# Light places turned two by two, six multiply-adds moved, three scatters and the reload of h cut into left and right columns

## The diff under test

Five parts. (1) The light places are gathered and turned in pairs, 5 with 7, 9 with 11 and 14 with 15: the first place's token numbers fill partitions 0 to 63, the second's 64 to 127, one gather brings both, eight transposes of 128 by 128 turn them, and the second place's product reads columns 64 to 127 of the shared strips. The row and column buffers are counted anew. (2) The scatters of places 10, 12 and 13 become two each, for columns 0 to 511 and 512 to 1023; each half waits for the same half of the place before if that was split, and a whole scatter waits for both. (3) The reload of h is eight transfers: the left columns of all tiles behind the left scatters, the right ones behind the right. (4) Six of the 80 multiply-adds leave the stage ahead of the attention for the mix of layer 0, their `w_ada` strips loaded behind the first expert weights, and those weights are asked for ahead of them; the others are dealt out otherwise by PLACES. (5) `w_out` has a semaphore for each part and its second part is asked for four strips earlier; the first mix product is in two halves, the first one earlier; a few semaphores are shared, and in the first stage one turn and one set of rows change their order.

```diff
 LASTS = (14, 15)
-SCATTERS = [E // 2 - sum(e % 2 == j for e in LASTS) for j in range(2)]
+SPLIT = (10, 12, 13)
+NS = len(SPLIT)
+SCATTERS = [E // 2 - sum(e % 2 == j for e in LASTS + SPLIT) for j in range(2)]
+FIRST_OF = {7: 5, 11: 9, 15: 14}
+TURNED = [e for e in range(E) if e not in FIRST_OF]
+NT = len(TURNED)
...
-        PLACES = [5, 15] + [3, 3, 2] * 6 + [3, 2, 2, 2, 2, 1] + [0] * 3
+        PLACES = [5, 9] + [2, 3, 3] * 6 + [2, 2, 3, 2, 2, 1] + [0] * 3 + [6]
+        BESIDE_MIX = len(PLACES) - 1
+        BEHIND_EXPERTS = sum(PLACES[:BESIDE_MIX])
         assert sum(PLACES) == NPC * KD
...
-        WO_AT = [5 * KD, 8 * KD]
+        WO_AT = [5 * KD, 8 * KD - 4]
...
+        def turns(l, e):
+
+            return l * NT + sum(q <= e for q in TURNED)
+
+        def gathers(l, e):
+
+            g = TURNED.index(e)
+            return l * len(range(g % 4, NT, 4)) + g // 4 + 1
+
+        def row_buf(e):
+
+            return TURNED.index(e) % 4
+
+        def col_buf(e):
+
+            return FIRST_OF.get(e, e) % 2
...
+                if n == BEHIND_EXPERTS:
+
+                    sp.wait_ge(proj_ready, len(PROJ))
+                    load_expert(0, 0, 0)
+                    load_expert(0, 1, 1, parts="ud")
                 load_ada(n)
-
-            sp.wait_ge(proj_ready, len(PROJ))
-            load_expert(0, 0, 0)
-            load_expert(0, 1, 1, parts="ud")
...
                 for j in range(2):
                     sp.wait_ge(y_out[j], 16 * SCATTERS[j] * (l + 1))
-                for t in range(T):
-                    sp.dma_start(h[:, t, :], h_dram[l][t * P:(t + 1) * P, :]).then_inc(h_in[t], 16)
+                for a in range(2):
+                    sp.wait_ge(side_out[a], 16 * NS * (l + 1))
+                    cols = slice(a * 512, (a + 1) * 512)
+                    for t in range(T):
+                        sp.dma_start(h[:, t, cols], h_dram[l][t * P:(t + 1) * P, cols]).then_inc(h_in[t], 16)
                 if l == 0:
 
                     for t in range(T):
-                        sp.wait_ge(h_in[t], 16 * 2)
+                        sp.wait_ge(h_in[t], 16 * 3)
                     for e in range(FIXED):
...
                 def scatter(e):
                     pool.wait_ge(y_ready, HEAD + l * E + e + 1)
-                    if e:
-
+                    if e - 1 in SPLIT:
+                        for a in range(2):
+                            pool.wait_ge(side_out[a], 16 * (NS * l + SPLIT.index(e - 1) + 1))
+                    elif e:
...
+                def scatter_side(e, a):
+
+                    n = SPLIT.index(e)
+                    if a == 0:
+                        pool.wait_ge(y_ready, HEAD + l * E + e + 1)
+                    if e - 1 in SPLIT:
+                        pool.wait_ge(side_out[a], 16 * (NS * l + n))
+                    else:
+                        pool.wait_ge(y_out[(e - 1) % 2], 16 * (l * SCATTERS[(e - 1) % 2] + (e - 1) // 2 + 1))
+                    at = side_i[:, a * NS + n:a * NS + n + 1]
+                    src = yrow[:, e % 2, a * 512:(a + 1) * 512]
+                    pool.indirect_dma_start(
+                        out=h_dram[l].rearrange("s (a d) -> (s a) d", a=2),
+                        out_offset=bass.IndirectOffsetOnAxis(at, 0), in_=src, in_offset=None,
+                        bounds_check=2 * SEQ - 1, oob_is_err=False, compute_op=ALU.add).then_inc(side_out[a], 16)
+
                 for e in range(E):
                     for i in range(TABLES):
                         if e == TABLE[i][0]:
                             pool.wait_ge(table_ready, l * TABLES + i + 1)
-                    if e >= 4:
-
-                        pool.wait_ge(xT_banked, l * E + e - 3)
-                    rows = H64 if e in HALF else P
-                    pool.indirect_dma_start(
-                        out=xg[0:rows, e % 4, :], out_offset=None, in_=xhat_dram[l],
-                        in_offset=bass.IndirectOffsetOnAxis(tok_i[0:rows, e:e + 1], 0),
-                        bounds_check=SEQ - 1, oob_is_err=False).then_inc(xg_in[e % 4], 16)
-                    if e >= 4:
+                    if e not in FIRST_OF:
+                        if e >= 4:
+
+                            pool.wait_ge(xT_banked, turns(l, e) - 4)
+                        pool.indirect_dma_start(
+                            out=xg[:, row_buf(e), :], out_offset=None, in_=xhat_dram[l],
+                            in_offset=bass.IndirectOffsetOnAxis(tok_i[:, e:e + 1], 0),
+                            bounds_check=SEQ - 1, oob_is_err=False).then_inc(xg_in[row_buf(e)], 16)
+                    if 4 <= e < SPLIT[0] + 4:
                         scatter(e - 4)
-                for e in range(E - 4, E):
-                    if e not in LASTS:
+                for e in range(SPLIT[0], LASTS[0]):
+                    if e in SPLIT:
+                        scatter_side(e, 0)
+                        scatter_side(e, 1)
+                    else:
                         scatter(e)
                 for j in range(2):
                     pool.wait_ge(y_out[j], 16 * SCATTERS[j] * (l + 1))
+                    pool.wait_ge(side_out[j], 16 * NS * (l + 1))
...
+                    for n in place_totals(BESIDE_MIX):
+                        ada_out(n)
...
+            for n in place_macs(BESIDE_MIX):
+                ada_mul(n)
             norm(1, 0)
             norm(1, 1)
             mix_in(2, 0)
...
-                dve.tensor_copy(tok_i[:, e0:e0 + n], tokf[:, 0:n]).then_inc(table_ready, 1)
+                link(dve.tensor_copy(tok_i[:, e0:e0 + n], tokf[:, 0:n]))
+                if half:
+                    for a in range(2):
+                        dve.tensor_scalar(side_i[:, a * NS:a * NS + 1], tokf[:, 2:3], 2.0, float(a),
+                                          ALU.mult, ALU.add)
+                        dve.tensor_scalar(side_i[:, a * NS + 1:(a + 1) * NS], tokf[:, 4:6], 2.0, float(a),
+                                          ALU.mult, ALU.add)
+                for e in TABLE[3 + half]:
+                    if e in FIRST_OF:
+                        ins = dve.tensor_copy(tok_i[H64:P, FIRST_OF[e]:FIRST_OF[e] + 1],
+                                              tokf[H64:P, e - e0:e - e0 + 1])
+                ins.then_inc(table_ready, 1)
...
-                    n = H64 if is_half(e, j) else P
+                    dve.wait_ge(xT_banked, turns(l, e))
                     for k in range(KD // 2, KD):
-                        ins = dve.tensor_scalar(xgT[:, j % 2, k, 0:n], turned_ps(e)[:, k * P:k * P + n],
+                        ins = dve.tensor_scalar(xgT[:, col_buf(e), k, :], turned_ps(e)[:, k * P:(k + 1) * P],
                                                 scl[:, 2 * l + 1, k:k + 1], modc[:, 2 * l + 1, 0, k:k + 1],
                                                 ALU.mult, ALU.add)
                     ins.then_inc(xT_dve, 1)
...
-                    if e not in LASTS and l * E + e >= 2:
-
+                    if e - 2 in SPLIT and e not in LASTS:
+                        for a in range(2):
+                            dve.wait_ge(side_out[a], 16 * (l * NS + SPLIT.index(e - 2) + 1))
+                    elif l and e < 2:
+                        for a in range(2):
+                            dve.wait_ge(side_out[a], 16 * l * NS)
+                    elif e not in LASTS and e >= 2:
                         dve.wait_ge(y_out[j % 2], 16 * (l * SCATTERS[j % 2] + 2 * i + j // 2))
...
-            for t in range(T):
+            for t in range(T - 1):
                 first_turn(t)
             first_strips(0)
+            first_turn(T - 1)
             first_cols(0)
...
                 if t == 0 and a == 0:
-                    pe.wait_ge(wout_in, 32)
-                    pe.wait_ge(proj_dve, len(PROJ) - act_before[-1])
-                if a == 0:
+                    pe.wait_ge(wout_in[qs[0] // 4], 16)
+                    m = len(PROJ) - 2 + qs[0] // 4
+                    pe.wait_ge(proj_dve, m + 1 - act_before[m + 1])
+                if a == 0 and qs[0] == 0:
...
+                if u == ATT_U - 2:
+                    mix_half(0, 0, range(0, 4))
                 if u:
                     turn_prob(u - 1)
                 for n in unit_places(u, 0, place_totals):
                     ada_total(n)
                 for m in BESIDE[u][0]:
                     project(m)
-                if u >= ATT_U - 2:
+                if u == ATT_U - 2:
+                    mix_half(0, 0, range(4, 8))
+                elif u > ATT_U - 2:
                     mix_half(u - ATT_U + 2, 0)
                 if u:
                     attend(u - 1)
...
             def expert_loop(l):
                 def turn_in(e, j, i):
 
-                    pe.wait_ge(xg_in[j % 4], 16 * (l * (E // 4) + i + 1))
-
-                    if not isinstance(e, int) or l * E + e > 1:
-                        done = l * E if isinstance(e, int) and e == 1 else l * E + e
+                    pe.wait_ge(xg_in[row_buf(e)], 16 * gathers(l, e))
+
```

(62 more changed lines are left out.)

2 lines of the change are left out of this document (removed).

## The computation

```python
def reference(x, c, w_ada, ...):                 # x (1, 512, 1024) f32
    cond = silu(c); h = x
    for layer in range(2):
        mod = cond @ w_ada[layer] + b_ada[layer]  # 6 pieces of 1024
        sh1, sc1, g1, sh2, sc2, g2 = split(mod, 6)
        u = rms_norm(h, norm_mix[layer]) * (1 + sc1) + sh1
        if layer == 0:                            # projection, windowed attention, short conv, w_out
            q, k, v, bg, cg, xv = split(u @ w_in)
            mix = concat([attention(q, k, v), bg * conv3(cg * xv)]) @ w_out
        else:
            mix = multiscale_pool_mixer(u, w_pool, pool_scale)
        h = h + g1 * mix
        u = rms_norm(h, norm_ffn[layer]) * (1 + sc2) + sh2
        # 16 experts in 4 groups; each token goes to 2 experts of its best group
        for e in range(16):
            hid = silu(u @ w_gate[e]) * (u @ w_up[e])            # 1024 -> 256
            out = out + gates[:, e] * (hid @ w_down[e])          # 256 -> 1024
        h = h + g2 * out
    return rms_norm(h, norm_final)
```

## The kernel as it stood

| what | value |
|---|---|
| median of three runs (lowest, highest) | 678.96 us (678.09, 681.13) |
| the profiled execution's own time / its span | 677.81 us / 676.0 us |
| PE, DVE, ACT, POOL busy in the span | 93%, 52%, 25%, 14% |
| 100 to 150 us (projection): PE, DVE busy | 50.00, 42.54 of 50 us |
| 150 to 200 us (attention): PE, DVE busy | 47.24, 48.60 of 50 us |
| 215 to 230 us (mix of layer 0): PE, DVE busy; DMA | 15.00, 2.65 of 15 us; 0.83 |
| 550 to 600 us (experts of layer 1): PE, DVE busy; DMA | 50.00, 15.15 of 50 us; 1.01 |
| 660 to 676 us (the end): PE, DVE busy; granted clock | 4.72, 9.29 of 16 us; 0.71 |

### Its profile

One profiled execution on the slowest core, in us unless ns is written; L12 is line 12 of the kernel. 1 busy time (PEld: TensorE's weight loads), 2 busy tenths in 40 slices (PEclk: granted clock), 3 DMA queues, 4 the chain that ended last, 5 costly groups with the idle time before them and its releaser, 6 DMA issues. The chain is left out here.

```text
span 676.0 us, 8218 instructions
## 1 busy us (share of the span) xinstructions
PE 628.7 (93%) x2801; PEld 322.8 (48%) x2801; DVE 352.5 (52%) x712; ACT 171.4 (25%) x437; POOL 97.0 (14%) x85
## 2 busy tenths in 40 slices
PE   4899989999899996899999999989699999999993
PEld 2455434444444453455554545368345455454541
DVE  4216598799997336955422331264785432233225
ACT  5100322333323322212211221242421221122113
POOL 0020001000000014122312331000112131233110
PEclk9999999999999999999999999999899999999997
DMA  8999988987989516699999999386779999999836
GB/s 318 361 365 394 383 314 305 326 297 249 321 303 395 200 63 220 243 400 362 348 331 348 346 318 307 103 297 243 252 263 407 364 353 332 362 331 327 292 64 249
DMA packets 68567, 203.75 MB, mean 301 GB/s; under 512 B 9633, under 2 KB 18965, under 8 KB 68524
## 3 DMA queue, kind: packets, MB, share of 16 engines
q1 hardware_dynamic: 58836, 183.63, 73.6%
q0 software_dynamic: 9040, 18.87, 11.6%
q10 hardware_dynamic: 648, 0.71, 0.3%
HBM read 189.90 MB, written 23.11 MB: 315 GB/s over the span
## 5 line engine op out<-in xcount | busy, mean ns | idle before, releaser
L1893 PE MATMUL ps<-ring,work 128*128 128x512 f32 x288 | 128.0, 595 | 0.6 <-DMA ring<-in_w_up_dram 0.5
L964 DVE SCALAR_TENSOR_TENSOR acc<-adaw,cond,acc 128x1024 f32<-128x1024 f32 x70 | 89.8, 1284 | 9.5 <-DMA adaw<-in_w_ada_dram 7.7
L1716 PE MATMUL psY<-xu,ring 128*128 128x512 f32 x192 | 86.9, 606 | 0.0
L1893 PEld LDWEIGHTS ps<-ring,work 128*128 128x128 f32 x288 | 53.9, 190 | 66.6 <-issue 66.6
L1415 DVE TENSOR_TENSOR work<-work,ps 128x256 f32<-128x256 f32 (+1 forms) x32 | 11.9, 371 | 130.7 <-ACT work L869 100.8
L869 ACT ACTIVATE work<-ps 128x256 f32<-128x256 f32 (+1 forms) x32 | 11.0, 344 | 227.5 <-PE ps L1893 165.4
L1929 PE MATMUL psY<-ring,work 128*128 128x512 f32 x144 | 65.2, 596 | 0.0
L1716 PEld LDWEIGHTS psY<-xu,ring 128*128 128x128 f32 x192 | 36.0, 193 | 44.6 <-issue 44.5
L628 POOL DMA_INDIRECT h_dram<-work x20 | 33.2, 1661 | 148.5 <-DMA h_dram<-work 82.3
L862 ACT ACTIVATE work<-psA,modc,scl 128x128 f32<-128x128 f32 (+1 forms) x120 | 42.5, 434 | 40.1 <-PE psA L1868 40.1
L1448 DVE SCALAR_TENSOR_TENSOR work<-psY,work,gbc 128x512 f32<-128x512 f32 x40 | 28.2, 746 | 36.8 <-PE psY L1929 36.8
(11 more groups left out here) (271 smaller groups left out, 745.4 us busy)
## 6 DMA issues: line engine op xcount, KB each, us to landing
adaw<-in_w_ada_dram SPq DMA_DIRECT2D x84, 512.0 KB, 5.1
ring<-in_w_gate_dram SPq DMA_DIRECT2D x48, 512.0 KB, 9.2
ring<-in_w_up_dram SPq DMA_DIRECT2D x48, 512.0 KB, 16.7
ring<-in_w_down_dram SPq DMA_DIRECT2D x48, 512.0 KB, 11.9
xu<-in_w_gate_dram SPq DMA_DIRECT2D x16, 512.0 KB, 8.9
xu<-in_w_up_dram SPq DMA_DIRECT2D x16, 512.0 KB, 15.7
xu<-in_w_down_dram SPq DMA_DIRECT2D x16, 512.0 KB, 15.1
work<-in_w_ada_dram SPq DMA_DIRECT2D x12, 512.0 KB, 10.0
```

What stands on the lines that cost most here:

```text
L964: dve.scalar_tensor_tensor(total, adaw[:, n % ABUF, :], cond[:, k:k + 1], total if k else brow[:, :], ALU.mult, ALU.add).then_inc(mac_step, 1)
L1716: ins = pe.matmul(bank, wt, uT[:, k, :], start=(k == 0), stop=(k == KD - 1))
L1893: ins = pe.matmul(gu_ps[j % 2][:, :].rearrange("p (a f) -> p a f", a=2), xgT[:, j % 2, k, :], w_gu(j % 4)[:, :, k, :], start=(k == 0), sto ...
```

## Forecast, written ahead of the run

Expert stages were taken as bound by TensorE with DMA nearly full, layer ends by transfers; 6.7 + 5 + 4 - 1.5 (overlap) + 0.5 = 14.7 us off 679.0 gives 664.3, predicted as 664.5, between 659.5 and 671.5 us.

## On the chip

The edit saved 0.94% of the run time.

The kernel after took 672.12 us (median of six executions, 670.77 to 672.98) and the kernel before, run with it, 678.46 us (676.12 to 681.13). The ratio is 0.9906, with a 95% interval of 0.9881 to 0.9932: 6.3 us faster, and not 14.5 us. The profiled execution took 670.77 us, with a span of 669.0 us.

What follows compares the result with a forecast made beforehand.

Steps and rivals of the forecast that it cites:

- the part at the layer ends: End of each layer: split scatters and reload of h by halves save about 5 us in layer 1, about 4 in layer 0.
- The scatters in halves: End of layer 1: a half lands some 5 us after issue, 13 right near 654.5 us instead of 658.2.
- The reload in columns: End of layer 1: left reload runs meanwhile, the right one is half as large, saving 1 to 2 us more.
- The turns: Expert stages: pairing light places removes 48 transposes, about 6.7 us in all, on the path while the weights keep up.
- The multiply-adds and the first stage: Ahead of the experts: six multiply-adds move to where VectorE idles; TensorE already almost full, so no more than 0.5 us.

## Review

### Why the prediction was wrong

It forecast 664.5 us, a gain of 14.5, and the kernel took 672.1, a gain of 6.3, just outside the stated 659.5 to 671.5 us. The direction held; the sum did not. The main cause is that the part at the layer ends (three scatters in halves, the reload of h in columns), to which more than half of the sum was given (5 + 4 us), gave nothing. With the scatters whole again and h reloaded in whole tiles the kernel took 669.4 us, a ratio of 0.9888 to the kernel before, and the changed kernel has 0.9906: the part is worth -1.2 us with an uncertainty of about 2.5. Measured gains came from two other parts: the paired turns, 4.3 us instead of 6.7, and the stage ahead of the experts, 3.6 us net instead of 0.5, each uncertain by 2.5 us too. The three add up to 6.7 us, near the 6.3 of the whole change. That the total missed its range by only 0.6 us is partly luck, since the term that was too small made up for 3 us of the two that were too large.

**The scatters in halves.** The prediction let the left half of place 12 go at 641.7 and the right half of place 13 land near 654.5, 12.8 us later, where whole scatters had taken 16.6 us. The halves did what it said: 12.6 us, the last half landing 4.9 to 5.0 us after its issue. The failed step is the whole that it compared them with. In the kernel before, the scatter of place 12 held the next one up for 9.9 us in layer 0 and 9.3 in layer 1. With whole scatters but all the rest of the change it was 7.3 and 7.4 us, and the last whole one landed 5.8 to 6.0 us after its issue, where it had been 6.2 and 7.3. So from the issue of place 12 to the last landing whole scatters need 13.1 to 13.3 us in the new schedule, and the halves save 0.4 to 0.8 us and not 3.7. The end of layer 1 did become 3.2 us shorter (from TensorE's adds of places 14 and 15 to the end 22.2 us before, 19.0 after), but it is 19.0 us with whole scatters too. What shortened the whole scatter of place 12 was read from the traces and not tried alone: beside it the expert weights moved 1.15 MB in layer 0 and 0.56 MB in layer 1 before, and 0.2 MB in the new schedule, where they were through earlier. Traffic is not all of it, for the scatter of place 13 in layer 1 had no weights beside it in either kernel and took 7.3 us before and 6.0 after; that part stays open. Two halves in place of one whole also need a second issue of 1.5 us: with place 10 split, place 11 went out 11.3 to 11.7 us after place 10's first issue, with it whole 9.9 to 10.2 us. What 12 and 13 gain by the split is spent there.

Why a half is not half as long: the whole scatter of place 13 shows 144 packets and 0.24 to 0.27 MB in the profile, and its two halves show about 300 packets (295 and 303 in the two layers) for about the same bytes. In layer 1 the window of the whole one shows no bytes in its first 2.0 us. The Trainium skill, "DMA: Bandwidth & Descriptors", section "Anatomy of one DMA", gives a DMA issued by GpSimd a fixed part of about 2 us beside the bytes; an estimate by its fit is 2.6 us for 0.27 MB and 2.3 for half of it, so that halving saves far less than half. The traces agree in that, but not in the size: 5.8 to 6.0 us for the whole and 4.9 to 5.0 for the half, and the measured times decide.

**The reload in columns.** The prediction gave it 1 to 2 us, since the left half would be under way and the right one is half as large. The failed step is what the next engine waits for. VectorE adds by tile, and a tile is complete only with its right half, which for the first tile is the fifth of eight transfers. At the end of layer 0 the first add began 5.6 us after the last landing, and 5.4 to 7.4 us at the layer ends of this kernel and of two others with columns, where whole tiles gave 3.3 to 4.4 us. The stretch from TensorE's adds to the first pooling product was 13.1, 13.5, 14.6 and 16.0 us in four kernels with columns and 11.4, 11.7 and 11.9 in three with whole tiles; the 10.3 us of the kernel with the pairs undone is no counterexample, as TensorE reached its adds there only as the last scatter landed (438.1 and 438.2 us). With the split scatters kept and only the reload whole, the kernel had a ratio of 0.9878, 1.9 us better, which is within the uncertainty of 2.5 us but leaves no room for a gain of 1 to 2 us.

**The turns.** The prediction counted 48 transposes, about 6.7 us of TensorE's busy time, as all on the path. The failed step is "all on the path". Each removed block stood between the turn of the hidden rows and the down product, where TensorE has to wait for ScalarE's copy anyway. Before, this took 1.23 us with eight transposes in it; after, 0.86 us without, 0.59 of it a wait (at place 13: 1.46 and 0.98). So a removed block gave 0.37 to 0.48 us, not 1.1. With eight cheaper transposes of a constant put in that gap, the down product started 0.03 us later (0.15 at place 13) and the kernel did not become slower (ratio 0.9907). What the blocks lost was partly made up by something not counted: the paired turns that stayed are shorter than the narrow ones they replace (1.12 instead of 1.35 us from turn to down product at places 3 and 12, 1.09 instead of 1.23 at place 7). These six differences add up to 1.8 us, and each stage gained 1.9. With the pairs undone in the changed kernel, it took 677.4 us at a ratio of 0.9969, 4.3 us more; its layer 1 is 2.1 us longer, and in its layer 0 a wait of 2.16 us for weights and slow products behind it stand beside such a loss.

**The multiply-adds and the first stage.** "No more than 0.5 us" was too low: with all that changed ahead of the experts undone the kernel took 674.2 us, ratio 0.9959, 3.6 us more. The argument that TensorE was full there was the error. The window from 100 to 150 us of the kernel before does show it busy throughout, but at 99.8 us TensorE had just waited 2.13 us for a multiply-add, ahead of the attention, and slower products followed at a granted clock of 0.53 (8.45 us for sixteen, where 7.13 is usual). The wait lies just outside that window, and the slow products count as busy in it. With this part of the change undone the wait was 1.80 us and the products took 8.83; in the changed kernel both are gone. The sum also had no term for the new order in the first stage, with which the projection starts 1.2 to 2.6 us earlier. In the changed kernel the attention began 5.8 us earlier.

**What gave it back.** The prediction did not see the new wait. With TensorE ahead, the first mix tile is finished while VectorE, which works in its written order, still has four multiply-adds of 5.25 us in all in front of taking that tile into h. TensorE idles 3.81 us and then gets a granted clock of 0.50, the 1.2 GHz level, until 204.0 us, so that its next sixteen products take 9.57 instead of 7.13 us. With the take-in moved ahead of three of these multiply-adds, and nothing else, the wait went away, the products took 7.03 us, and the kernel took 666.4 us, ratio 0.9842, which is 4.3 us less. This was the part of the missing gain that was on the path and could be had.

### What to carry to other kernels

A piece of work that stands in the shadow of a wait is worth only its excess over that wait: before counting an instruction's busy time as gain, ask what the next instruction waits for when it is gone. When one engine is made to run ahead, go through the order of the engine that it meets next, because work that used to be free there can come to stand on the path, and the idle stretch may cost clock as well. Look for waits just outside a window that shows an engine full. Size a transfer by what it lasts in the traffic of the new schedule, and cut a transfer along the direction in which its consumer reads.

### What was not expected of the hardware

Eight transposes whose rows are read with a stride of eight floats took 199 ns for each weight load, and eight that read neighbouring floats 138 ns; in PE busy time 0.14 and 0.093 us (11.8 us / 84 and 3.9 / 42). The two also read different tiles, and the stride was not varied alone. The Trainium skill, "SBUF — State Buffer", section "Door 1: The DMA port swizzle", says that SBUF is read in lines of 16 bytes and that each access to a new line pays, so that 4-byte data can be strided only up to four elements for free; this trace agrees in direction. Narrow turns of 64 rows were not cheaper than full ones: 0.14 against 0.145 us for each transpose, and the step that holds them was longer, 1.35 us against 1.12.

A wait of 3.8 us on PE was followed by about 4.2 us at a granted clock of 0.50, so that the wait cost 2.4 us more than its own length. It is not always so: of five traces with this wait (3.55 to 4.33 us), four show the slow stretch behind it, sixteen products in 9.4 to 10.0 us, and one, with a wait of 3.60 us, shows a granted clock of 1.00 and 7.04 us.
